# A transformer kernel in split fp32: a second pair of split tensors, and a new order for ScalarE's sigmoids, copies and weight splits

### What does this kernel compute?

```python
def second_block(x, ...):
    for l in range(DEPTH):                      # DEPTH = 2
        u = x @ w_in[l]                         # 1024 -> 7168
        u_conv, dq, dk, dv, mq, mk, mv, g = jnp.split(u, offs, axis=-1)
        y_a = conv_branch(u_conv, ...)          # ends in silu(layer_norm(h)) @ w_conv_out
        y_b = diff_attention(dq, dk, dv, ...)
        y_c = moba_attention(mq, mk, mv, ...)
        gates = jax.nn.sigmoid(g + b_gate[l]).reshape(B, S, N_BRANCHES, D)
        m = gates[:, :, 0] * y_a + gates[:, :, 1] * y_b + gates[:, :, 2] * y_c
        x = layer_norm(DEEPNORM_ALPHA * x + m @ w_o[l], ln1_g[l], ln1_b[l])
        h = jnp.square(jax.nn.relu(x @ w_ff1[l] + b_ff1[l]))      # 1024 -> 4096
        x = layer_norm(DEEPNORM_ALPHA * x + h @ w_ff2[l] + b_ff2[l], ln2_g[l], ln2_b[l])
    return x
```

### What does the change do?

- Two new tensors, `aside_hi` and `aside_lo`, lie in the region `r3` behind the place of `mT`. They take the split of the gated sum `mT` (the input of w_o) and of the first four pairs of hidden tiles (the input of w_ff2). The split of `mT` goes pair by pair as each pair of the third branch is added; the split of the first hidden tiles goes between the relus.
- The gate tiles leave PSUM by Identity with the bias. The sigmoid is then taken in place for a whole branch of eight tiles: for the first branch behind step 4 of the attention, for the others behind the first and the second slab after it. VectorE waits for each branch by itself.
- The silu of the convolution, and the splits ahead of the output projections in the first block, move behind the copies of their attention step.
- At the start ScalarE splits weights before it takes the turned inputs, runs one small activation early, and takes the sines and lambda behind two slabs.
- At the end of each mixture round ScalarE takes the four sums of squares, and VectorE waits for them.

```diff
         slabs = sb("slabs", [P, SLABS, SLAB])
         r1 = sb("r1", [P, 8192])
         r2 = sb("r2", [P, 6144])
+        with nc.sbuf_tensor("mT_place", [P, KD * SEQ], F32), \
+                nc.sbuf_tensor("aside_hi", [P, KD, SEQ], F32R) as aside_hi, \
+                nc.sbuf_tensor("aside_lo", [P, KD, SEQ], F32R) as aside_lo:
+
+            aside = tuple(y[(slice(None),) * 3] for y in (aside_hi, aside_lo))
         r3 = sb("r3", [P, 8192])
...
         sq_parts = small[:, 16:24].rearrange("p (t i) -> p t i", t=TT)
+        sq_sums = small[:, 236:242].rearrange("p (t i) -> p t i", t=TT)
         rstd = small[:, 32:64]
...
         gates_ready, gates_used, mT_ready = sem("gates_ready"), sem("gates_used"), sem("mT_ready")
         relu_ready, h_ready = sem("relu_ready"), sem("h_ready")
         x_final = sem("x_final")
-        vecs_ready = sem("vecs_ready")
+        vecs_ready, table_in = sem("vecs_ready"), sem("table_in")
         ff_read = sem("ff_read")
         moe = []
         for l in range(DEPTH):
             moe.append({n: sem(f"moe{l}_{n}") for n in (
                 "a_full", "a_free", "v_full", "v_free", "t_full", "t_free", "e_full", "e_free", "sg_ready", "exp_ready",
-                "gates_in", "hs_ready", "h_ready", "down_done", "y_free", "pe_done", "act_done", "dve_done", "turn_go")})
+                "gates_in", "hs_ready", "h_ready", "down_done", "y_free", "pe_done", "act_done", "dve_done", "turn_go",
+                "x_added")})
             moe[l]["full"] = [sem(f"moe{l}_full{i}") for i in range(SLOTS_E)]
 
         PER_PAIR = 2 * PER_GROUP
...
                 for i in range(4):
                     split_pair[i] = n_lo.up()
                 for _ in range(3):
-                    tokens()
-                tokens_by_tile()
+                    tokens(aside)
+                tokens_by_tile(aside)
                 turn_split_x()
                 for _ in range(16):
                     features(a_full)
...
                 for i in range(16):
                     split_slab(2, D, False)
                     pe.wait_ge(xT_lo, n_lo.up())
+                    y = aside if i < 4 else xT
                     if i == 15:
                         w = [half_weights(1, D) for _ in range(2)]
                         for t in range(TT):
                             for k in range(2):
                                 for n in range(2):
-                                    last = mm3(banks[2 * t + n], both(xT, ALL, 2 * (i % 4) + k, slice(t * P, (t + 1) * P)),
...
                         exps(g + 1)
                     fill(g)
                     copies(g)
+                    behind(g)
 
             def sines_and_lambda():
                 act.wait_ge(angle_ready, 1)
...
                 f(lam, lam, ACT.Exp).then_inc(lam_exp, 1)
 
             def mixer1(l):
-                if l == 0:
-                    turned_hi(KD, lambda k: vec("attn_norm", KD * l + k))
-                    begin(8)
-                else:
-                    begin(8)
-                    turned_hi(KD, lambda k: vec("attn_norm", KD * l + k))
+                begin(8)
+                turned_hi(KD, lambda k: vec("attn_norm", KD * l + k))
+                slab_evac()
+                slab_evac(lambda: nc.scalar.copy(k_rope[0:MLA_QK, :], bank_a()[0:MLA_QK, 0:SEQ]).then_inc(a_free, 1))
                 if l == 0:
                     sines_and_lambda()
-                slab_evac()
-                slab_evac(lambda: nc.scalar.copy(k_rope[0:MLA_QK, :], bank_a()[0:MLA_QK, 0:SEQ]).then_inc(a_free, 1))
                 for b in range(2):
                     slab_evac(lambda: nc.scalar.copy(kT[:, 2 * b:2 * b + 2, :], two(bank_a())).then_inc(a_free, 1))
                 for b in range(2):
...
                         for pair in range(HEADS // 2):
                             nc.scalar.copy(kM[0:HD, 2 * pair:2 * pair + 2, :], two(bank_a())[0:HD]).then_inc(a_free, 1)
                         act.drain().then_inc(qk_raw, 2)
+
+                def behind(g):
                     if g == 3:
                         split(first + STAGES)
 
-                attention(fill)
+                attention(fill, behind)
                 turned_hi(KD // 2, lambda k: vec("fox_out_norm", 4 * l + k))
                 split(first + STAGES + 2)
                 turned_hi(KD // 2, lambda k: vec("mla_out_norm", 4 * l + k - 4), KD // 2)
...
                             expert_input(1, j - PER_PAIR, ps_v[:, 3, :])
                         if j % PER_GROUP == 1 and j > 1:
                             sums(j // PER_GROUP - 1)
+                    for t in range(TT):
+                        for n in range(2):
+                            act.wait_ge(m["x_added"], r * (2 * TT) + 2 * t + n + 1)
+                            f(part(r2, 4896, BANK), x[:, t, n * BANK:(n + 1) * BANK], ACT.Square, scale=D ** -0.5,
+                              accum_out=sq_sums[:, t, n:n + 1])
+                            act.drain()
                 act.drain().then_inc(m["act_done"], 1)
 
             def mixer2(l):
...
                     bank = two(bank_a())
                     for i in range(2):
                         n = 2 * done.n + i
-                        last = f(gates[:, n, :], bank[:, i, :], ACT.Sigmoid, bias=vec("b_gate_2", 24 * l + n))
+                        last = f(gates[:, n, :], bank[:, i, :], ACT.Identity, bias=vec("b_gate_2", 24 * l + n))
                     last.then_inc(a_free, 1)
                     done.up()
 
                 def fill(g):
                     for _ in range(FILL[g]):
                         slab_evac(gate_bank)
+
+                def sigmoids(branch):
+                    y = gates[:, branch * KD:(branch + 1) * KD, :]
+                    f(y, y, ACT.Sigmoid)
+                    act.drain().then_inc(gates_ready, 1)
+
+                def behind(g):
+                    if g == 4:
+                        sigmoids(0)
                     if g == len(STEPS) - 2:
-
                         act.wait_ge(conv_norm, l + 1)
                         for i in range(4):
                             f(cv[:, i, :], cd[:, i, :], ACT.Silu, bias=vec("conv_ln_b_2", 4 * l + i),
                         act.drain()
                         nc.scalar.copy(xT[0][:, 0:4, :], cv).then_inc(xT_hi, 1)
 
-                attention(fill)
-                act.drain().then_inc(gates_ready, 1)
-                for _ in range(2):
+                attention(fill, behind)
+                for branch in (1, 2):
                     slab_evac()
+                    sigmoids(branch)
                 turned_hi(KD, lambda k: vec("diff_subln_g_2", l) if k < 4 else None)
-                for _ in range(4):
+                for _ in range(3):
                     slab_evac()
-                act.wait_ge(mT_ready, l + 1)
                 for i in range(4):
-                    nc.scalar.copy(xT[0][:, 2 * i:2 * i + 2, :], mT[:, 2 * i:2 * i + 2, :]).then_inc(xT_hi, 1)
+                    if i == 2:
+                        slab_evac()
+                    act.wait_ge(mT_ready, 4 * l + i + 1)
+                    nc.scalar.copy(aside[0][:, 2 * i:2 * i + 2, :], mT[:, 2 * i:2 * i + 2, :]).then_inc(xT_hi, 1)
                 for _ in range(4):
                     slab_evac()
                 turned_hi(KD, lambda k: None)
+
+                def hidden_hi(i):
+
+                    act.wait_ge(h_ready, 16 * l + i + 1)
+                    if i >= 8:
+                        act.wait_ge(ff_read, 15 * l + i - 3)
+                    nc.scalar.copy((aside if i < 4 else xT)[0][:, 2 * (i % 4):2 * (i % 4) + 2, :],
+                                   hT[:, 2 * i:2 * i + 2, :]).then_inc(xT_hi, 1)
+
                 for s in range(16):
                     def relu():
                         bank = two(bank_a())
...
                         act.drain().then_inc(a_free, 1)
 
                     slab_evac(relu)
-
-                def hidden_hi(i):
-
-                    act.wait_ge(h_ready, 16 * l + i + 1)
-                    if i >= 4:
-                        act.wait_ge(ff_read, 15 * l + i - 3)
-                    nc.scalar.copy(xT[0][:, 2 * (i % 4):2 * (i % 4) + 2, :],
-                                   hT[:, 2 * i:2 * i + 2, :]).then_inc(xT_hi, 1)
-
-                for i in range(3):
-                    hidden_hi(i)
+                    if 4 <= s < 12 and s % 2 == 0:
+                        hidden_hi(s // 2 - 2)
+
                 for i in range(16):
-                    if i + 3 < 16:
+                    if 4 <= i + 3 < 16:
                         hidden_hi(i + 3)
                     slab_evac()
 
             act.sem_inc(a_free, 2)
             act.wait_ge(vecs_ready, 1)
+
+            f(lam[:, 0:1], vec("attn_norm", 0), ACT.Copy, scale=vec("attn_norm", 0)).then_inc(table_in, 1)
             for l in range(DEPTH):
                 mixer1(l)
                 mixture(l)
...
                 v_.tensor_tensor_reduce(scratch, y, y, 1.0 / D, 0.0 if i else EPS1, ALU.mult, ALU.add,
```

(57 more changed lines are left out.)

### Where does the old version spend its time?

One profiled execution on the slowest core, in us unless ns is written; L12 is line 12 of the kernel. 1 busy time (PEld: TensorE's weight loads), 2 busy tenths in 40 slices (PEclk: granted clock), 3 DMA queues, 4 the chain that ended last, 5 costly groups with the idle time before them and its releaser, 6 DMA issues.

```text
span 1840.4 us, 29072 instructions
## 1 busy us (share of the span) xinstructions
PE 1649.9 (90%) x11508; PEld 1372.2 (75%) x11508; DVE 748.2 (41%) x1531; ACT 679.2 (37%) x1173; POOL 795.2 (43%) x332
## 2 busy tenths in 40 slices
PE   5989899997988999869989888989799898889896
PEld 4868555447777555439988888988699888889885
DVE  4446211125446111135873344124448733441244
ACT  2443211112343111114365533544343655335442
POOL 2512000005212000018754466868588544668685
PEclk8988899998988999989999799999899988999998
DMA  7216799993218999975532244545455332445450
GB/s 243 91 69 264 293 420 420 421 421 141 92 37 330 368 421 421 420 324 184 167 122 102 92 145 185 186 153 191 137 172 172 115 115 92 143 188 185 153 190 23
DMA packets 55941, 386.86 MB, mean 210 GB/s; under 512 B 6272, under 2 KB 7680, under 8 KB 10496
## 3 DMA queue, kind: packets, MB, share of 16 engines
q1 hardware_dynamic: 55808, 385.01, 55.5%
HBM read 383.94 MB, written 1.05 MB: 209 GB/s over the span
## 4 chain that ended last, share of the span: by engine, by line
PE 77%; DVE 10%; ACT 5%; issue 3%; DVEq 2%; POOL 2%; DMA 1%; ACTq 1%; POOLq 0%; SPq 0%
PE ps_a L894 11%; PE ps_v L524 8%; PE ps_a L524 8%; PE ps_v L525 8%; PE ps_v L526 8%; PE ps_a L525 7%; PE ps_a L526 7%; PE ps_o L918 6%; PE ps_o L651 2%; POOL w_lo L2064 2%; PE ps_v L944 1%; ACT w_hi L1116 1%; ACT r L1155 1%; PE ps_v L623 1%; PE ps_v L872 1%
## 5 line engine op out<-in xcount | busy, mean ns | idle before, releaser
L2064 POOL TENSOR_TENSOR w_lo<-slabs,w_hi 128x1024 fp32r<-128x1024 f32 x328 | 795.0, 2432 | 1025.7 <-ACT w_hi L1116 730.6
L1116 ACT CAST w_hi<-slabs 128x1024 fp32r<-128x1024 f32 x328 | 340.5, 1045 | 382.5 <-PE ps_v L526 277.3
L524 PE MATMUL ps_a<-xT_hi,w_hi 128*128 128x256 f32 (+1 forms) x1360 | 394.7, 290 | 14.5 <-POOL w_lo L2064 13.8
L525 PE MATMUL ps_a<-xT_lo,w_hi 128*128 128x256 f32 (+1 forms) x1360 | 388.4, 286 | 0.0
L526 PE MATMUL ps_a<-xT_hi,w_lo 128*128 128x256 f32 (+1 forms) x1360 | 388.1, 285 | 0.0
L524 PE MATMUL ps_v<-w_hi,xT_hi 128*128 128x256 f32 (+2 forms) x768 | 252.9, 329 | 35.4 <-DVE xT_lo L1467 19.6
L524 PEld LDWEIGHTS ps_a<-xT_hi,w_hi 128*128 128x128 f32 (+1 forms) x1360 | 264.4, 194 | 21.4 <-POOL w_lo L2064 16.9
L525 PEld LDWEIGHTS ps_a<-xT_lo,w_hi 128*128 128x128 f32 (+1 forms) x1360 | 264.6, 195 | 1.5 <-issue 1.4
L526 PEld LDWEIGHTS ps_a<-xT_hi,w_lo 128*128 128x128 f32 (+1 forms) x1360 | 264.2, 194 | 0.0
L525 PE MATMUL ps_v<-w_lo,xT_hi 128*128 128x256 f32 (+2 forms) x768 | 250.7, 326 | 0.0
L526 PE MATMUL ps_v<-w_hi,xT_lo 128*128 128x256 f32 (+2 forms) x768 | 250.1, 326 | 0.0
(11 more groups left out here) (269 smaller groups left out, 2488.6 us busy)
## 6 DMA issues: line engine op xcount, KB each, us to landing
slabs<-in_weights SPq DMA_DIRECT2D x162, 1024.0 KB, 4.8
r<-in_w_gate SPq DMA_DIRECT2D x32, 1024.0 KB, 15.8
r<-in_w_up SPq DMA_DIRECT2D x32, 1024.0 KB, 16.4
slabs<-in_w_up SPq DMA_DIRECT2D x28, 1024.0 KB, 18.2
r<-in_w_down SPq DMA_DIRECT2D x28, 1024.0 KB, 18.0
slabs<-in_w_down SPq DMA_DIRECT2D x24, 1024.0 KB, 18.1
slabs<-in_w_gate SPq DMA_DIRECT2D x20, 1024.0 KB, 17.5
w_places<-in_w_gate SPq DMA_DIRECT2D x8, 1024.0 KB, 13.7
```

The costliest lines, as they stand in the source:

```text
L524: mm(o, w[0], y[0], start=start, stop=False, skip_group_check=True)
L525: mm(o, w[0], y[1], start=False, stop=False, skip_group_check=True)
L1116: nc.scalar.copy(w_hi[:, j % STAGES, 0:n].rearrange("p (k n) -> p k n", n=src.shape[2]), src).then_inc(hi_ready, 1)
L2064: nc.gpsimd.tensor_tensor(lo, src, hi.bitcast(F32), ALU.subtract).then_inc(lo_ready, 1)
```

### How fast was the old version?

| what | value |
|---|---|
| time, median of 3 runs | 1839.58 us (1837.68 to 1843.77) |
| the profiled execution | 1842.92 us |
| its span | 1840.4 us, 29072 instructions |
| TensorE busy | 1649.9 us (90%) |
| VectorE busy | 748.2 us (41%) |
| ScalarE busy | 679.2 us (37%) |
| GpSimd busy | 795.2 us (43%) |
| mean granted TensorE clock | 0.94 of full speed |
| chain that ended last | PE 77%, DVE 10%, ACT 5%, issue 3% |

### What was predicted before the run?

The prediction took TensorE, busy 90% of the span, to bound the kernel. It summed 18 + 7 + 8 - 4 + 8 + 3 = 40 us, kept 38, and forecast 1802 us, 8 in 10 between 1786 and 1820.

### Faster or slower?

The edit saved 2.7% of the run time.

| kernel | median us | range | ratio to before, 95% interval |
|---|---|---|---|
| before | 1841.67 (4 runs) | 1837.68 to 1846.87 | 1 |
| changed | 1792.47 (4 runs) | 1791.74 to 1794.38 | 0.9733 [0.9705, 0.9761] |

The account below looks back on a forecast made before the run.

Parts of the forecast that it names:

- The second pair at w_ff2: Handover at w_ff2: splitting while TensorE reads the old pair; with w_o, 18 us of waits off and 7 us of clock back.
- The second pair at w_o: Handover at w_o: the same early split of its input; with w_ff2, 18 us of waits off and 7 us clock.
- The second block's attention: Fewer table loads and silu behind the copies: 8 us back in both layers, less 4 us for the third sigmoid.
- the third sigmoid: Right behind a split, ahead of the turned copies TensorE waits for: about 2 us by 1.06 us, minus 4 us.
- The start: Kernel start: splitting weights first and taking the angles later, against a wait up to 5.8 us and a table load: 8 us.
- The mixture's end: End of each mixture: four squares of 0.69 us leave VectorE's chain, one on ScalarE remains; 1.5 us twice, 3 us.

### Why the time came out as it did

**The main cause.** Most of the gain is TensorE's clock, not idle time: the same 11508 matmuls took 1614.1 us for 1649.9, which is 35.8 of the 51.4 us between the two profiled spans, and the mean granted clock rose from 0.94 to 0.964. The largest single part is the order of ScalarE's work in the first block's attention: it now takes three weight splits (2.9 us) behind its copies for TensorE and not ahead of them. That ended a stop of 2.64 us in each layer; the clock there went from 0.89 to 1.00, and both attentions together took 170.9 us for 188.5. With only this order put back the kernel took 1810.8 us for 1792.47, 18.3 us more, with the clock at 0.91 in both attentions; in its profile they took 15.2 us of 22.1 us more, and 3.7 us of the rest lie in the first mixture, unexplained. The second part is the second pair of split tensors at w_ff2: with the hidden tiles alone put back into the one pair the kernel took 1808.2 us, 15.7 us more. The third is the order at the start: 1801.6 us with it undone, 9.1 us more.

**The forecast** was 1802 us (1786 to 1820) for a measured 1792.47, faster as forecast and inside the range. Its sum was 40 us, cut to 38, where the medians show 49.2. That it came within 10 us is in part luck: it left the largest part out, 17.6 us by the stages, and put the second block's attention at 4 us for 10.9, while it had the second pair 6 to 9 us and the mixture's end 2 us too high, and these errors partly cancel.

- *The second pair at w_ff2*: that ScalarE and VectorE can split the first hidden tiles while TensorE still reads the old pair was rightly read. The waits of 5.3 and 5.4 us went, with a part of the half clock behind them; put back alone, this part cost 15.7 us.
- *The second pair at w_o* is the step that failed: the same was said for the gated sum, and that both places together take 18 us of waits off and give 7 us of clock back. Here the wait of 4.4 us only became one of 3.5 us at the second pair of tiles, with the clock at 0.58 for 7 us behind it. VectorE's early splits run beside GpSimd's weight splits: two of them took 2.65 and 2.63 us, ending 0.55 us after GpSimd's, where they take 0.7 us without them. With the gated sum alone put back into the one pair the kernel took 1795.5 us, 3.0 us more, and the stages around w_o were about as long with the second pair as without it (59.3 and 61.0 us for 60.1 and 60.8); the intervals of the two times overlap. So the pair is worth 16 to 19 us and not 25.
- *The weight splits in the first block's attention* were left out of the sum altogether, though the row of waits for ScalarE's copies, 16.5 us in six waits, had them in it, and though the low clock behind such a stop was used for another stage. It was the largest part: 17.6 us by the stages, 18.3 us with the old order put back.
- *The second block's attention* was sized at 8 us less 4. The two stages that hold it took 10.9 us less. Of the pieces, the third sigmoid stands where it was said: it ends at 1525.29, the turned copies follow, and TensorE's wait behind them is 3.36 us where it was 1.34 and 1.35. So this costs 4 us in both layers, as forecast. In each layer a wait of 4.51 us for the copies behind silu went and one of 3.13 us came at the last values, as was said. The batches themselves are worth little: with the sigmoid tile by tile again the kernel took 1794.0 us, 1.5 us more. That the rest of the gain in this stage is silu's new place is argued and not shown, as it was not undone alone; the clock rose there from 0.89 and 0.92 to 0.95.
- *The start* was sized at 8 us; the stage took 7.4 us less, and with the old order there the kernel took 1801.6 us, 9.1 us more. Not foreseen is what it costs: the first weight splits now run beside VectorE's norm, whose last small steps took 2.2 us for 0.16, and the first turn starts at 19.91 us for 14.66. The waits for the weights that went, 8.7 us in two, were worth more. The forecast had this term as waits; TensorE's busy time in this stage is 4.6 us less (41.77 for 46.40), so over half of it is again matmuls that took less time.
- *The mixture's end* was sized at 3 us, and the two mixtures together took 0.7 us less (302.8 and 363.1 us for 303.3 and 363.3); it was not undone alone. VectorE's last sums and squares did get 1.5 us shorter in the second mixture (5.99 to 4.47 us from the first sum to the reduction), but there the row of `final_norm` is what is waited for, and its DMA took 7.24 us for 5.75. In the first mixture the forecast's price was already off: three of the squares took 1.84, 2.01 and 1.27 us beside GpSimd's weight splits before, and not 0.69. With the squares gone three small steps of the norm met the splits in their place, 2.31, 2.22 and 1.48 us for 0.16 each, and TensorE's wait behind them grew from 10.31 to 11.29 us.

Here are the three small steps: first VectorE's timeline at the end of the first mixture of the changed kernel, then GpSimd's (start us, us):

```profile
400.02 0.16 DVE L1441 SCALAR_TENSOR_TENSOR small<-small 128x2 f32<-128x2 f32 x1
400.26 2.31 DVE L1443 SCALAR_TENSOR_TENSOR small<-small 128x2 f32<-128x2 f32 x1
402.64 2.22 DVE L1445 SCALAR_TENSOR_TENSOR small<-small 128x2 f32<-128x2 f32 x1
404.94 1.48 DVE L1447 TENSOR_TENSOR small<-small 128x2 f32<-128x2 f32 x1
```

```profile
400.21 6.19 POOL L2100 TENSOR_TENSOR w_lo<-slabs,w_hi 128x1024 fp32r<-128x1024 f32 x3 [241.51 <-ACT w_hi L1123]
```

Two elements per partition take about as long as GpSimd's split of 1024 (6.19 us for three): it is a wait that the profile counts as busy time. This is how VectorE can show more busy time for fewer instructions: of its 26 us more, 23 stand in the start and the first attention, where four operations of 128x256 and 128x128 took 10.2 us beside GpSimd's splits for 1.4 before.

What stays open: the clock. Put back to one split ahead of the copies, the first block's attention kept its full clock in the first layer (0.3 us longer) and lost a part of it in the second (4.2 us longer, clock 0.94), at stops of 0.75 and 1.10 us followed by stops of 1.8 us in both. No run here tells what in the work before decides it. The 2 us by which the start differs between profiles of kernels with the same start are not explained either, nor the 3.7 us that the first mixture took more in both kernels with splits ahead of the copies. The parts undone one by one are therefore no exact shares of the 49.2 us.

### What carries over to other kernels?

Where TensorE bounds a kernel, look at the granted clock of every stage and not only at its waits: stops of 2.64 and 3.00 us cost 7.2 and 8.0 us when they were put back here, nearly all of it as matmuls that took longer behind them. Where ScalarE stands in line for two consumers, give it first what TensorE is waiting for, and let work for later, such as weight splits, follow. Before moving VectorE work to an earlier moment, look at what GpSimd does there: operations with two SBUF inputs waited out GpSimd's here, those of two elements per partition like those of 512.

### What did the runs show of the hardware?

- The clock fell and rose by stages with hardly a change in idle time: in the first block's attention TensorE was idle 12.1 us at a clock of 0.89 before, and 12.5 us at 1.00 after. The two levels are 1.2 and 2.4 GHz, and by an estimate a mean of 0.89 over 93.7 us is about 21 us at the lower one (2 x 0.11 x 93.7). That busy time gives the full clock, and that it isn't there from the outset, is also what the Trainium skill states (TensorE: Matmul & The Clock Gate, What's actually happening). The trace agrees: in the changed kernel the clock was 0.50 for 3.6 us behind a wait of 11.29 us, and the 16 transposes there took 3.65 us; the kernel's first 16 took 3.67 us, where eight took 1.04 us in a stretch at 1.00. For those first ones the rows give 1.00, which their length doesn't bear out.
- VectorE's operations with two SBUF inputs waited for the GpSimd split that they met. Those of 512 elements per partition took up to 2.65 us for 0.69 and ended 0.55 us after the split; those of 2 elements took up to 2.31 us for 0.16; one with an input in PSUM took 0.68 us beside a split. Two inputs are not needed for it: four TENSOR_SCALAR of 128x256 with one tensor input took 5.28 us beside splits and 1.01 us before the change, and one of 128x4 took 2.20 us for 0.17. The Trainium skill (SBUF — State Buffer, Who interferes with whom) says that an instruction with two SBUF inputs contends with a GpSimd instruction that reads SBUF, that the lock is exclusive, and that the order of issue decides who blocks. The trace agrees: the three VectorE operations that started later took 2.65, 2.12 and 2.63 us and ended just after GpSimd's.
- Identity took no table load of its own in the attention steps: loads for exp and sigmoid went from 30 to 10, at 1283 ns each, and came back with the sigmoid tile by tile. The kernel with the 30 loads and without the batches took 1.5 us more, which is not to be told from the changed kernel.
